# Halving more of the input projection ahead of the first token block, and moving eight rows ahead of the spreading of the dense gates

**Trace summary.** The page is one execution under the profiler, slowest core; times in us unless marked ns, Lnnn a source line. Parts: engine busy times, 40 slices in busy tenths (PEclk is TensorE's granted clock), DMA queues, the critical chain, the costliest instruction groups (busy, mean ns, idle before and its releaser), DMA issues.

```text
span 1536.7 us, 15991 instructions
## 1 busy us (share of the span) xinstructions
PE 1398.2 (91%) x5179; PEld 912.2 (59%) x5179; DVE 1169.8 (76%) x2266; ACT 271.8 (18%) x636; POOL 675.7 (44%) x578
## 2 busy tenths in 40 slices
PE   2999999989999999999999958889999969999960
PEld 2474677555568888888888846654444424444420
DVE  4640364667999999999999889996777858675678
ACT  1413011001212121211211237750000000000001
POOL 1002300325875454545555552215556555556560
PEclk8899999999999999999999979999999989999985
DMA  9954110549989999999999983329999999999982
GB/s 346 407 206 164 55 41 28 178 166 353 351 279 411 374 393 368 379 366 387 393 406 399 408 332 92 94 75 366 408 409 409 409 409 409 401 409 409 406 338 106
DMA packets 138920, 474.09 MB, mean 309 GB/s; under 512 B 15019, under 2 KB 30933, under 8 KB 134741
## 3 DMA queue, kind: packets, MB, share of 16 engines
q0 software_dynamic: 75648, 274.24, 47.2%
q1 hardware_dynamic: 59334, 194.65, 32.7%
q10 hardware_dynamic: 3856, 4.19, 0.8%
HBM read 464.64 MB, written 8.39 MB: 308 GB/s over the span
## 4 chain that ended last, share of the span: by engine, by line
DVE 40%; DMA 26%; PE 18%; issue 7%; DVEq 6%; POOL 3%; ACT 0%; POOLq 0%; ACTq 0%
DMA rings<-in_peer_v,idx 20%; DVE yf L1117 12%; PE pa L1303 7%; DVE rings L1093 6%; DMA rings<-in_peer_u,idx 4%; DVEq L1048 3%; PE pb L1427 3%; DVE temps L1149 2%; DVE hT L1152 2%; DVE big L1166 2%; PE pb L1303 2%; POOL rings L510 2%; DVE temps L1017 1%; DVE temps L1020 1%; PE pb L1291 1%
## 5 line engine op out<-in xcount | busy, mean ns | idle before, releaser
L510 POOL DMA_INDIRECT rings<-in_peer_v,idx x256 | 299.2, 1169 | 420.8 <-DVE yf L1117 305.4
L510 POOL DMA_INDIRECT rings<-in_peer_u,idx x256 | 305.8, 1194 | 268.1 <-DVE idx L1028 99.9
L1093 DVE CUSTOM_DVE_ANT_0 rings<-rings,h2f 128x1024 f32<-128x1024 f32 x256 | 320.7, 1256 | 86.0 <-DMA rings<-in_peer_u,idx 85.2
L1117 DVE SCALAR_TENSOR_TENSOR yf<-rings,temps,yf 128x1024 f32<-128x1024 f32 x234 | 303.1, 1295 | 74.5 <-DMA rings<-in_peer_v,idx 70.3
L1614 PE MATMUL pa<-rings,big 128*128 128x512 f32 x256 | 122.3, 600 | 14.7 <-DMA rings<-in_peer_v 13.0
L1614 PE MATMUL pb<-rings,big 128*128 128x512 f32 x256 | 120.3, 593 | 0.0
L1614 PE MATMUL pa<-hT,big 128*128 128x512 f32 x256 | 120.3, 592 | 0.0
L1614 PE MATMUL pb<-hT,big 128*128 128x512 f32 x256 | 120.3, 593 | 0.0
L1303 PE MATMUL pa<-hT,big 128*128 128x256 f32 (+2 forms) x368 | 117.7, 478 | 0.0
L1568 PE MATMUL pa<-hT,rings 128*128 128x256 f32 x512 | 113.1, 379 | 0.0
L1568 PE MATMUL pc<-hT,rings 128*128 128x256 f32 x512 | 113.1, 379 | 0.0
(11 more groups left out here) (232 smaller groups left out, 1626.6 us busy)
## 6 DMA issues: line engine op xcount, KB each, us to landing
rings<-in_peer_ut SPq DMA_DIRECT2D x64, 512.0 KB, 6.7
hT<-in_peer_ut SPq DMA_DIRECT2D x64, 512.0 KB, 6.8
rings<-in_peer_v SPq DMA_DIRECT2D x64, 512.0 KB, 6.8
hT<-in_peer_v SPq DMA_DIRECT2D x64, 512.0 KB, 6.7
big<-in_w_mod SPq DMA_DIRECT2D x24, 1024.0 KB, 9.7
big<-in_w_in SPq DMA_DIRECT2D x12, 1024.0 KB, 5.7
big<-in_wq_tiles SPq DMA_DIRECT2D x8, 1024.0 KB, 7.6
big<-in_w_out SPq DMA_DIRECT2D x1, 4096.0 KB, 16.5
```

What stands on the lines that cost most here:

```text
L510: pool.indirect_dma_start(ring, None, table[:, :], bass.IndirectOffsetOnAxis(ap=idx_col, axis=0)).then_inc(landed, 16)
L1093: nc.vector.tensor_tensor_reduce(out=u, in0=u, in1=h2f[:, n % 2, :], scale=1.0, scalar=0.0, op0=ALU.mult, op1=ALU.add, accum_out=dots[:, n ...
L1117: nc.vector.scalar_tensor_tensor(out=y, in0=v, scalar=coef, in1=y, op0=ALU.mult, op1=ALU.add).then_inc(s_vu, 1)
```

**Starting point.**

| | before |
|---|---|
| median of 3 runs | 1544.61 us (1543.53 to 1546.09) |
| the profiled execution | 1538.74 us, span 1536.7 us |
| TensorE (PE) busy | 1398.2 us, 91% |
| VectorE (DVE) busy | 1169.8 us, 76% |
| GpSimd (POOL) busy | 675.7 us, 44% |
| ScalarE (ACT) busy | 271.8 us, 18% |
| moved by DMA | 474.09 MB, mean 309 GB/s |

**Task.**

```python
h = x * (1 + scale1) + shift1
cb, cc, ch, q, k, v, r, glr = split(h @ w_in)
y_conv = cb * causal_conv3(cc * ch)              # 512 channels
o = chunked_gated_linear_attention(q, k, v, g(glr))
y_gla = rms_norm(o) * gla_norm_g * silu(r)       # 4 heads of 128
x1 = layernorm(alpha * x + (1 + gate1) * (concat(y_conv, y_gla) @ w_out))
h2 = x1 * (1 + scale2) + shift2
# PEER: 8 heads, 128 x 128 experts, 16 chosen per token and head
q = h2 @ peer_wq
s1, i1 = top_k(q[..., 0] @ keys[0], 16); s2, i2 = top_k(q[..., 1] @ keys[1], 16)
top, pos = top_k(all 256 sums s1 + s2, 16); idx = i1 * 128 + i2 at pos
a = gelu(peer_u[idx] . h2)
y = sum(softmax(top) * a * peer_v[idx])
out = layernorm(alpha * x1 + (1 + gate2) * y)
```

**Patch.**

- The four projections of r (the silu gate) and the four of the first two convolution tiles are cut to the first 256 tokens as well. The other 256 tokens of all eight tiles follow behind the first product with W_out; for four tiles W_in is loaded again (1 MB each). The gate of the second half of the tokens is multiplied in later.
- cc is copied straight into the array of the convolution; its taps are a function of their own.
- VectorE's order in the front is new: 16 dots of group 0 and 4 of group 1 come ahead of `add_x(2)` and `front(2)`, two more ahead of `front(3)`.
- Dense choices begin in group 3, four there, instead of in group 2; ScalarE's gelus of dots (`bundle`) are placed anew.
- x1 is written by GpSimd over groups 3 to 5.
- The spreading stands 8 rows into group 9 (row 152), and TensorE adds the 16 V rows 128 to 143 in it, all of one group.

```diff
-        dense_in = {2: 3, 3: 3, 4: 3, 5: 3, 6: 2, 7: 2}
+        dense_in = {3: 4, 4: 3, 5: 3, 6: 3, 7: 3}
...
-        bundle_after = {2: 9, 3: 33, 4: 57, 5: 81, 6: 102, 7: 123}
+        bundle_after = {3: 15, 4: 40, 5: 63, 6: 86, 7: 108, 8: 124}
...
-        SPREAD_AT = TOPK * (LAST_DENSE + 1)
-        BY_TENSOR = range(SPREAD_AT - LAG, SPREAD_AT - LAG + 20)
+        SPREAD_AT = TOPK * 9 + 8
+        BY_TENSOR = range(SPREAD_AT - LAG, SPREAD_AT - TOPK // 2)
...
+        again = [10, 11, 2, 4]
+        again_slot = [1, 2, 3, 1]
...
+            elif t in (q_tile, k_tile):
+                jobs += [(n, "q" if t == q_tile else "k", i, i, 0, SEQ) for i in range(2)]
             else:
...
+                kind, first = kind_of(t)
+                jobs += [(n, kind, first + i, i, 0, HALF_SEQ) for i in range(2)]
+        for t in (3, 5, 1, 10, 11, 2, 4, 0):
+            n = len(tiles) + again.index(t) if t in again else tiles.index(t)
+            kind, first = kind_of(t)
+            later += [(n, kind, first + i, i, HALF_SEQ, SEQ) for i in range(2)]
...
+            def load_win_again(i):
+
+                sp.wait_ge(s_job, n_first + (2, 4, 6, 8)[i])
+                col = WT * again[i]
+                sp.dma_start(w_ring[:, again_slot[i], :, :],
+                             w_in[:, col:col + WT].rearrange("(k p) c -> p k c", p=P)).then_inc(s_w[again_slot[i]], 16)
...
+            def gate_output(hd, lo, hi):
+                y = mixT[:, CC + hd, lo:hi]
+                return nc.vector.scalar_tensor_tensor(out=y, in0=y, scalar=pcol[:, 10 + hd:11 + hd],
+                                                      in1=r_[:, hd, lo:hi], op0=ALU.mult, op1=ALU.mult)
+
+            def gate_dense_half():
+                for hd in range(GH):
+                    dve.wait_ge(s_ja, read_by[n_first + 6 + hd][1])
+                    gate_output(hd, HALF_SEQ, SEQ).then_inc(s_mixd, 1)
...
-                if n == 2 and s < 12:
-                    x1(s // 3, s % 3)
+                if 3 <= n <= 5 and s % 4 == 1:
+                    x1(*divmod(4 * (n - 3) + s // 4, 3))
...
             add_x(0)
             front(0)
-            conv_job(n_first)
-            conv_job(n_first + 1)
+            conv_job(n_first + 2)
+            conv_job(n_first + 3)
+            taps(2, HALF_SEQ, SEQ)
+            taps(3, HALF_SEQ, SEQ)
             first_select(0)
+            add_x(1)
+            front(1)
             conv_job(n_first + 4)
             conv_job(n_first + 5)
-            for s in range(3):
-                dot(0, s)
-            add_x(1)
-            front(1)
-            conv_job(n_first + 6)
-            conv_job(n_first + 7)
-            for s in range(3, 9):
+            for s in range(6):
                 dot(0, s)
             first_select(1)
+            for s in range(6, 11):
+                dot(0, s)
+            conv_job(n_first + 12)
+            conv_job(n_first + 13)
+            taps(0, HALF_SEQ, SEQ)
+            taps(1, HALF_SEQ, SEQ)
+            gate_dense_half()
+            dve.drain()
+            conv_job(n_first + 14)
+            conv_job(n_first + 15)
+            for s in range(11, TOPK):
+                dot(0, s)
+            group(1, 0, 4)
             add_x(2)
             front(2)
-            for s in range(9, 12):
-                dot(0, s)
+            group(1, 4, 6)
             add_x(3)
             front(3)
-            for s in range(12, TOPK):
-                dot(0, s)
-            for n in range(1, NF):
-                group(n)
-                if n == LAST_DENSE:
+            group(1, 6)
+            for n in range(2, NF):
+                if n == SPREAD_AT // TOPK:
+                    group(n, 0, SPREAD_AT % TOPK)
                     dense_weights()
+                    group(n, SPREAD_AT % TOPK)
+                else:
+                    group(n)
```

More of the change, by code:

```diff
@@ L255, in build @@
         s_mix = sem("mix_ready")
+        s_mixd = sem("mix_of_dense_half_ready")
         s_wg = sem("w_out_rows_gated")
@@ L304, in build @@
             chosen = [("F", n + 1)] + [("D", j) for j in dense_of[n]]
+            if n == 3:
+                chosen = chosen[1:3] + chosen[:1] + chosen[3:]
             for c_, which in enumerate(chosen):
@@ L313, in build @@
         for j in range(2, len(order)):
-            r = TOPK + 14 if j == 2 else reads_at[j - 2] + 5
+            r = reads_at[j - 2] + 5 if j > 3 else 3 * TOPK - 6 + 3 * (j - 2)
             load_at.setdefault(r, []).append(j)
@@ L334, in u_bank @@
             return bank[(i + 4) % 8]
-        LAST_DENSE = 8
-        SPREAD_AT = TOPK * (LAST_DENSE + 1)
-        BY_TENSOR = range(SPREAD_AT - LAG, SPREAD_AT - LAG + 20)
+        SPREAD_AT = TOPK * 9 + 8
+        BY_TENSOR = range(SPREAD_AT - LAG, SPREAD_AT - TOPK // 2)
         row_half_at = {2 + 3 * k + half: (row, half) for k, row in enumerate(BY_TENSOR) for half in range(2)}
-        last_of_group = TOPK * LAST_DENSE - 1
+        WITHIN = BY_TENSOR[0] // TOPK
         WT = 256
@@ L351, in build, with kind_of @@
         jobs, later = [], []
+        again = [10, 11, 2, 4]
+        again_slot = [1, 2, 3, 1]
+        def kind_of(t):
+            if t >= r_tile:
+                return "r", 2 * (t - r_tile)
+            return ("cb", "cc", "ch")[t // 2], 2 * (t % 2)
         for n, t in enumerate(tiles):
@@ L356, in build @@
                 jobs += [(n, "v", (t - v_tile, i), i, 0, SEQ) for i in range(2)]
[L357 to L360, removed]
-            else:
-                kind = ("cb", "cc", "ch")[t // 2]
-                jobs += [(n, kind, 2 * (t % 2) + i, i, 0, HALF_SEQ) for i in range(2)]
-                later += [(n, kind, 2 * (t % 2) + i, i, HALF_SEQ, SEQ) for i in range(2)]
+            elif t in (q_tile, k_tile):
+                jobs += [(n, "q" if t == q_tile else "k", i, i, 0, SEQ) for i in range(2)]
+            else:
+                kind, first = kind_of(t)
[4 more added lines that the diff above has]
+            later += [(n, kind, first + i, i, HALF_SEQ, SEQ) for i in range(2)]
         n_first = len(jobs)
@@ L372, in build, with w_load @@
             read_by.append((e, counts[e]))
-        n_attn = sum(job[1] not in ("cb", "cc", "ch") for job in jobs)
-        job_bank = [j % 4 if j < n_attn else (j - n_attn) % 2 if j < n_first else (j - n_first) % (4 if j < n_first + 6 else 2)
+        n_attn = sum(job[1] not in ("cb", "cc", "ch") for job in jobs[:n_first])
+        job_bank = [j % 4 if j < n_attn else (j - n_attn) % 2 if j < n_first else (j - n_first) % 2
                     for j in range(len(jobs))]
         before = [max((m for m in range(j) if job_bank[m] == job_bank[j]), default=None) for j in range(len(jobs))]
-        first_job = [min(j for j, job in enumerate(jobs) if job[0] == n) for n in range(len(tiles))]
-        last_job = [max(j for j, job in enumerate(jobs) if job[0] == n) for n in range(len(tiles))]
+        n_loads = len(tiles) + len(again)
+        first_job = [min(j for j, job in enumerate(jobs) if job[0] == n) for n in range(n_loads)]
+        last_job = [max(j for j, job in enumerate(jobs) if job[0] == n) for n in range(n_loads)]
         def w_slot(n):
-            return (n - len(tiles)) % 4
+            return (n - len(tiles)) % 4 if n < len(tiles) else again_slot[n - len(tiles)]
+        def w_load(n):
+            return sum(w_slot(m) == w_slot(n) for m in range(n + 1))
         MT = 3 * KC
@@ L451, in _ @@
             sp.dma_start(skeys[0], keys_t[0]).then_inc(s_sk[0], 16)
-            sp.wait_ge(s_job, n_first + 6)
+            def load_win_again(i):
[3 more added lines that the diff above has]
+                             w_in[:, col:col + WT].rearrange("(k p) c -> p k c", p=P)).then_inc(s_w[again_slot[i]], 16)
+            for i in range(4):
+                load_win_again(i)
+            sp.wait_ge(s_job, n_first + 10)
             sp.dma_start(wq[1], wq_tiles[1]).then_inc(s_wq[1], 16)
@@ L525, in gather_v @@
                 if row == RV - 1:
-                    pool.wait_ge(s_sc, 4)
+                    pool.wait_ge(s_sc, 3)
                     pool.nop(nofuse=True)
@@ L539, in gather_v @@
                     pool.wait_ge(s_vu, row - RV + 1)
+                    pool.nop(nofuse=True)
+                elif row == 0:
+                    pool.wait_ge(s_mixd, GH)
                     pool.nop(nofuse=True)
@@ L660, in copy_job @@
                 elif kind == "r":
-                    nc.scalar.activation(r_[:, i, :], src, ACT.Silu).then_inc(s_ja, 1)
+                    nc.scalar.activation(r_[:, i, lo:hi], src[:, 0:hi - lo], ACT.Silu).then_inc(s_ja, 1)
                 else:
-                    copy(cgate_of(i, lo, hi), split(src) if hi - lo == SEQ else src[:, 0:hi - lo]).then_inc(s_ja, 1)
+                    copy(uconv[:, i, lo:hi], src[:, 0:hi - lo]).then_inc(s_ja, 1)
             def square(hd):
@@ L676, in _ @@
                     gate_logs()
-                if j == n_attn - 3:
+                if j == n_attn - 5:
```

(108 more changed lines are left out.)

4 lines of the change are left out of this document (removed).

**Predicted.** VectorE, TensorE and the DMA engines were taken as all full from the first rows to the spreading, only the DMA engines behind it. 10 us earlier spreading + 15 us behind it = 25 us off: 1520 us, range 1506 to 1538.

**After the run.** Run time went down by 0.89%.

The changed kernel takes 1528.07 us (median of 4 runs, 1527.30 to 1532.31) against 1544.07 us before (1542.81 to 1546.09): ratio 0.9911, 95% interval 0.9889 to 0.9933. Measured once more, beside another kernel, it gave 1530.63 against 1542.35 us, ratio 0.9927 (0.9899 to 0.9955). So it is some 0.7 to 0.9% faster. The profiled executions have spans of 1536.7 us before and 1525.6 us after.

A forecast was written before the change was run, and what follows sets the result against it.

The forecast's parts named there:

- First choice and first gathers 25 us earlier: Front: eight projections halved ahead of the first product with W_out move 29 us of TensorE work behind it; some 25 us earlier.
- VectorE's idle time: Between 278 and 400 us: VectorE's idle time, 16 and 12 us, should shrink by about 5 us.
- The eight rows cost 20 us ahead of the spreading: Ahead of the spreading: VectorE does eight more rows, 8 x (1.20 + 1.13), with drains 20 us.
- The spreading starts 10 us earlier: Start of the spreading of the dense gates: about 10 us earlier, near 900 us.
- TensorE's first dense half may slip some 10 us: TensorE's dense half ahead of the spreading: start may slip some 10 us, as VectorE normalises blocks 2 and 3 later.
- Behind the spreading 12 rows less: Behind the spreading: DMA engines bring 8 U and 4 V rows less, 12 x 0.52 MB at 409 GB/s, 15 us.
- The spreading itself was to stay at 123 us: The spreading of the dense gates: its length stays 123 us.
- the forecast of that trade: Eight rows moved across the spreading: 20 us more on VectorE ahead of it, 15 us less for the DMA engines behind.
- 30 us were forecast from it: Front: first choice and gathers some 25 us earlier, and VectorE's idle time between 278 and 400 us about 5 us less.

**Why the direction was right and several steps were not.**

The main cause of the 16 us (11.1 us in the traces) is the front. Cutting the eight projections of r and of the first two convolution tiles to the first half of the tokens puts the first product with W_out 29.1 us earlier and the first dot 22.4 us earlier. With the whole change but the spreading left where it was, the kernel already takes 0.9925 of the time before (0.9895 to 0.9954), like the whole change (0.9911 and 0.9927); with only the r projections at full width again it takes 0.9989. Eight rows moved ahead of the spreading and nothing else make the kernel 0.25% slower (1.0012 to 1.0039). The placing of the dense choices makes no difference that can be told (1530.75 against 1530.63 us). VectorE's new order in the front and the writing of x1 over groups 3 to 5 were not taken back by themselves, so what part of the gain they carry is open; with both in place, the r projections alone cost 9 to 10 us.

- First choice and first gathers 25 us earlier, since TensorE projects without a gap ahead of them: right. The product with W_out starts 29.1 us earlier and the first gather 25.0 us (268.1 to 243.1). The first dot is 22.4 us earlier, as VectorE normalises block 1 ahead of it now.
- VectorE's idle time, 16 and 12 us from 278 to 340 and from 340 to 400 us, shrinks by 5 us: wrong. In the same stretches it is 21 and 12 us. From the first dot to the end of 144 rows its waits for ScalarE, TensorE and transfers are 37.9 us before (25.3 for U rows, 5.7 for V rows, 6.9 for ScalarE's square root in the normalisation) and 47.3 us after (20.1 and 15.0 for rows, 10.4 for TensorE's late projections, 1.8 for the square root). The lead of 22.4 us is 15.9 us at row 144. VectorE starts earlier, but into waits for the postponed projections, and then into a stretch in which transfers and TensorE are full as well. The lead at row 144 differs from trace to trace, 12.1 us in a second one of the same kernel.
- The eight rows cost 20 us ahead of the spreading: a third too small. They took 29.7 us (893.8 to 923.5), because the four stages of a whole choice of 16 experts, for group 10, stand in those eight rows; with that choice moved behind the spreading the same rows took 22.2 us. The kernel has them at rows 0, 2, 4 and 6 of group 9, which was there to be read.
- The spreading starts 10 us earlier: the step that failed. It starts 13.8 us later (909.7 to 923.5), by 2.6 us at the start of the rows, 11.5 us of waits (5 hoped for, 6.5 lost) and 9.7 us of the eight rows, 23.8 us in all. (In the second trace it starts at 927.4 us.)
- TensorE's first dense half may slip some 10 us: it did not; it starts at 448.2 us instead of 450.3 and is done at 890.5 us, 33 us ahead of the spreading.
- Behind the spreading 12 rows less, at 409 GB/s 15 us: the term was too small. From the start of the second dense half to the end it was 23.4 us less, and 23.0 us less with only the rows moved. The missing 8 us are at the end, by this estimate from the traces. TensorE's second dense half takes 455 us wherever it starts (1029.3 to 1484.0, 1041.6 to 1496.8). Before, the gathers outlasted it by 24 us, with 221, 332 and 136 GB/s in the last stretches. What was left unused of 409 GB/s there is 4.6 + 1.9 us in the first two stretches and 4.4 us up to 1507.7; after, it is 3.0 us up to 1496.5. That is 7.9 us less, and with the 15.4 us of the twelve rows 23.3. The forecast called only the DMA engines full there; TensorE, 187 of 200 us busy from 1100 to 1300 us, is the other limit. Its 455 us hold one wait for streamed V rows, 13.1 us long, and end at 1496.8 us, together with the last gathered V row (1496.5); with more rows moved ahead no such tail would be left to shorten.
- The spreading itself was to stay at 123 us, which is the width of the stretch it was read from (912 to 1035 us); from its start to the second dense half it is 119.6 us before and 118.1 after.

The two errors on the moved rows cancel, which is luck: 9.7 us too little ahead of the spreading, 8.4 us too little behind it, and 1.5 us in it. So the forecast of that trade, a loss of 5 us, was near the 3.9 us that the rows cost when moved alone. On top of the new front the medians tell no loss (1530.63 us and 0.9927 with them, 1528.81 us and 0.9925 without), but from row 144 to the end the traces take 629.1 to 631.8 us with the spreading at row 152 and 627.0 and 627.9 us with it at row 144. What is left is the front: 30 us were forecast from it (25 at the start, 5 of idle time), and 15.9 us are there at row 144. That term was mis-sized by 14.1 us, and 25 less 14 is the 11 us of the traces; by the medians it was 16 us.

That the second side is the DMA engines' is seen in the stretch from 1100 to 1300 us, 409 GB/s before and 408 after at a share of 1.03. The Trainium skill, page "Perfetto Trace Analysis", section "Roofline", says that a single active core can draw more than its 358 GB/s share of memory bandwidth, up to about 435 GB/s of its 16 DMA engines. The trace agrees: 409 GB/s lies between the two.

**What to carry to other kernels.**

Look for the point where the first block of work can start, and move what other blocks need behind it; here 29 us of postponed projections gave 25 us at the first gather, 22 us at the first dot and 11 to 16 us at row 144 and at the end, and the rest went into waits of a stretch in which three resources were already full. When a barrier is moved by some rows, count everything that is interleaved with those rows, and on the other side look at the tail and not only at the saturated middle: work moved across is free only while the side that receives it has room. Where a piece of work stands inside a full stretch matters little, as the dense choices show: 29 us at row 48 and none at row 128.

**What was not expected of the hardware.**

- From 480 to 720 us the DMA engines of the kernel before have a share of 1.00 at 377 to 385 GB/s, and from 800 to 880 us 1.02 at 404 GB/s; behind the spreading it is 1.03 at 409. A full share thus stands for rates 8% apart. The changed kernel has 387 GB/s at share 1.00 from 800 to 880 us, and 402 GB/s at 1.02 with the dense choices where they were, so the rate goes with where the choices stand. It reaches row 128 no earlier for that (834.6 against 835.2 us). What in the order of transfers makes the difference was not tried.
- One and the same kernel puts its first product with W_out at 195.2 us in one profiled execution and at 197.6 in another, its first dot at 250.2 and 252.6, and its spreading at 923.5 and 927.4. Two kernels with the same front have the product at 199.4 and 199.3 us. TensorE's granted clock goes with it: from 150 to 200 us it is 1.00 in the first (2.4 GHz throughout), 0.93 in the second and 0.90 with the spreading put back (1.2 GHz in a part of the stretch), while TensorE is busy in all 50 us of each and the order of its work up to there is the same in all three programs. From the product to the first dot it is 55.0 us in every one. So 2 to 4 us between single traces come from the clock in the front. Not all of the spread does: two traces with the product at 195.2 and 194.8 us have row 144 at 893.8 and 897.1.
- TensorE's second dense half is not an even stream. In the traces read for it TensorE waits once, about 236 us behind the start of that half, for 13 us: in the kernel before until 1265.7 us, in the changed kernel until 1278.1.

```profile
1265.69 3.73 PE L1614 MATMUL pa<-rings,big 128*128 128x512 f32 x4 [12.97 <-DMA rings<-in_peer_v]
```

```profile
1278.12 3.78 PE L1676 MATMUL pa<-rings,big 128*128 128x512 f32 x4 [13.11 <-DMA rings<-in_peer_v]
```

Since TensorE and the gathers end together in the changed kernel, this wait lies on one of the two limits of its end. What holds that one transfer up was not tried.
